# A new table of places for the mixer units among the feed-forward units

**Trace summary.** One profiled execution on the slowest core, in us unless ns is written; L12 is line 12 of the kernel. 1 busy time (PEld: TensorE's weight loads), 2 busy tenths in 40 slices (PEclk: granted clock), 3 DMA queues, 4 the chain that ended last, 5 costly groups with the idle time before them and its releaser, 6 DMA issues.

```text
span 3951.1 us, 65996 instructions; the slowest of 8 cores (3932.7 to 3951.1 us)
## 1 busy us (share of the span) xinstructions
PE 3852.2 (97%) x23536; PEld 2151.3 (54%) x23536; DVE 1996.1 (51%) x3976; ACT 1131.4 (29%) x2133; POOL 313.7 (8%) x538
## 2 busy tenths in 40 slices
PE   7999989999999999999999999999999999999998
PEld 4666545555555666566654454454445566564443
DVE  3444556553455566544454655544445566435344
ACT  3121422145431123233332211343324221442112
POOL 0000011000000100100000101000000001000000
PEclk9999999999999999999999999999999999999999
DMA  7777676847844456867756247734665437332443
GB/s 153 154 149 133 78 111 123 196 87 144 149 79 75 86 89 146 135 104 109 114 87 75 52 94 153 142 65 103 136 141 96 68 56 158 61 65 58 76 90 100
DMA packets 169528, 423.81 MB, mean 107 GB/s; under 512 B 82592, under 2 KB 93600, under 8 KB 150816
## 3 DMA queue, kind: packets, MB, share of 16 engines
q0 software_dynamic: 78752, 305.43, 48.0%
q1 hardware_dynamic: 90464, 114.18, 10.6%
HBM read 696.26 MB, written 65.92 MB: 193 GB/s over the span
## 4 chain that ended last, share of the span: by engine, by line
PE 93%; DMA 4%; DVE 1%; issue 1%; ACT 1%; POOL 0%; DVEq 0%; SPq 0%; ACTq 0%; POOLq 0%
PE ps L712 45%; PE ps L725 23%; PE ps L937 6%; PE ps L784 6%; PE ps L962 3%; PE ps L773 3%; DMA Ud<-mt 1%; DMA mring<-w_in 1%; PE ps L915 1%; PE ps L883 1%; PE ps L1025 1%; DMA xT<-x 1%; PE ps L698 1%; PE ps L992 1%; PE ps L688 1%; PE ps L1014 1%
## 5 line engine op out<-in xcount | busy, mean ns | idle before, releaser
L712 PE MATMUL ps<-hF,fring 128*128 128x352 bf16 (+2 forms) x10240 | 1890.3, 344 | 15.2 <-DVE hF L1391 13.2
L712 PEld LDWEIGHTS ps<-hF,fring 128*128 128x128 bf16 x10240 | 997.0, 98 | 836.1 <-issue 40.4
L1427 DVE TENSOR_TENSOR gT<-sg,ps 128x512 bf16<-128x512 f32 (+2 forms) x640 | 379.0, 593 | 1272.6 <-PE ps L712 1121.7
L1410 DVE SCALAR_TENSOR_TENSOR xT<-ps,xT 128x384 f32<-128x384 f32 (+2 forms) x1440 | 843.0, 596 | 314.2 <-PE ps L725 165.0
L725 PE MATMUL ps<-gT,fring 128*128 128x512 bf16 (+2 forms) x5120 | 944.4, 343 | 3.4 <-DVE xT L1410 3.4
L1124 ACT ACTIVATE sg<-ps 128x512 f32<-128x512 f32 (+2 forms) x640 | 332.6, 521 | 1507.7 <-PE ps L712 1501.2
L725 PEld LDWEIGHTS ps<-gT,fring 128*128 128x128 bf16 x5120 | 497.3, 98 | 409.5 <-issue 7.5
L784 PE MATMUL ps<-mring,hM 128*128 128x512 bf16 (+1 forms) x1088 | 255.3, 387 | 13.7 <-DMA mring<-w_in 11.5
L937 PE MATMUL ps<-hM,mring 128*128 128x352 bf16 (+2 forms) x1280 | 232.9, 342 | 0.0
L1072 ACT ACT_TABLE_LOAD x157 | 201.4, 1283 | 2.8
L937 PEld LDWEIGHTS ps<-hM,mring 128*128 128x128 bf16 x1280 | 125.0, 98 | 103.6 <-issue 0.5
(11 more groups left out here) (144 smaller groups left out, 2138.3 us busy)
## 6 DMA issues: line engine op xcount, KB each, us to landing
fring<-w1a POOLq DMA_DIRECT2D x64, 512.0 KB, 7.2
fring<-w3a POOLq DMA_DIRECT2D x64, 512.0 KB, 10.3
fring<-w2a POOLq DMA_DIRECT2D x64, 512.0 KB, 8.0
fring<-w1b POOLq DMA_DIRECT2D x64, 512.0 KB, 6.4
fring<-w3b POOLq DMA_DIRECT2D x64, 512.0 KB, 8.8
fring<-w2b POOLq DMA_DIRECT2D x64, 512.0 KB, 7.0
mring<-Td SPq DMA_DIRECT2D x26, 1024.0 KB, 6.8
mring<-w_in POOLq DMA_DIRECT2D x24, 1024.0 KB, 12.1
```

The lines of the kernel that those rows point to most:

```text
L712: q = mm(PF[key][:, 0:w], lhsT=self.wk(dd)[:, k, c0:c0 + 128], rhs=hF[:, k, o:o + w], start=(k == 0), stop=(k == 7))
L1410: q = stt(out=xT[:, dc, x0:x0 + w], in0=P[key][:, 0:w], scalar=scale, in1=xT[:, dc, x0:x0 + w], op0=ALU.mult, op1=ALU.add)
L1427: tt_(out=self.gT[:, fc, o:o + w], in0=self.sg[n % 2][:, 0:w], in1=PF[key][:, 0:w], op=ALU.mult).then_inc(*T.up("gT", (s, g, fc, t), frees ...
```

**Starting point.**

| what | before |
| --- | --- |
| median of 3 runs | 3947.38 us |
| profiled execution | 3952.95 us |
| its span, slowest core | 3951.1 us (the cores: 3932.7 to 3951.1) |
| TensorE busy | 3852.2 us, 97% |
| VectorE / ScalarE / GpSimd busy | 1996.1 / 1131.4 / 313.7 us |
| mean granted TensorE clock, that core | 0.986 |
| chain that ended last | TensorE 93%, DMA 4%, VectorE 1%, issue 1%, ScalarE 1% |

**Computes.**

```python
def trunk_layer(x, ...):
    x = x + 0.5 * swiglu(rmsnorm(x, g_ffn1), w1a, w3a, w2a)
    h = rmsnorm(x, g_mix)
    proj = h @ w_in
    c_a, c_g, r_q, r_k, r_v, r_g = jnp.split(proj, cuts, axis=-1)
    conv_out, new_buf = conv_mixer(c_a, c_g, conv_buf, conv_w, conv_b, conv_ln_g, conv_ln_b)
    ret_out, new_s = retention_mixer(r_q, r_k, r_v, r_g, pos, ret_s, ret_gn_g)
    x = x + jnp.concatenate([conv_out, ret_out], axis=-1) @ w_out
    x = x + cross_attn(rmsnorm(x, g_ca), mem_k, mem_v, w_cq, w_co)
    x = x + 0.5 * swiglu(rmsnorm(x, g_ffn2), w1b, w3b, w2b)
    return x, new_buf, new_s
# swiglu(h, w1, w3, w2) = (silu(h @ w1) * (h @ w3)) @ w2; D_MODEL 1024, D_FF 4096
# retention: 4 heads of 128, chunks of 128 tokens, each from the state that the one before left
```

**Modification.** All strings of `PLACES` (for the memory keys and values, then the mixers layer by layer and part by part) have other digits. A digit is the number of feed-forward units that go ahead of one mixer unit. There are 995 digits as before and they add up to 1060 as before; the order of the mixer units among themselves and of the feed-forward units among themselves stays. Nothing else in the file is touched. In layer 0, part A, the stretch from the last GLU unit to the scores of the first chunk was (a number with a plus is that many feed-forward units)

```diff
--- before.py
+++ after.py
@@ -334,19 +334,19 @@
 DIGITS = "0123456789abcdefghijklmnopqrstuvwxyzABCDEFGHIJKLMNOPQRSTUVWXYZ"
 
 PLACES = (
-    "n62350ca5490007115g370i620",
-    "e31111120000020001010001000014000010100000110000000010000000100000000100010000020100000100101000100000020000000000000000"
-    "010000010000000001121104110010110000110111000000020002000100100000010000001100001101011002000000201001010000010100001001"
-    "01000000001000010100101001101010000010000101001101000000011106116",
-    "085020443021100000020305200101011446400000021218103500035010222000200027011012000010109820391010428400015221010201000001"
-    "510720411811d22200111000b07222102041140d3612052",
-    "521131001010010020212002001030100210000000103100000200100000101000100100020120010000003011011100100020210000101100101010"
-    "000200200030202200201013400001111000112132000000101030000300000110000000001211001101010111032000301211310030101104111001"
-    "01001102020010002100015000011100211001010104001011102100231106116",
-    "143213003001001101170001000100001111000110100101003100100000110100011151310000400011002016110010300000100301020028000000"
-    "00011020011401110011100111240500122121002201061",
-    "402302i3o10cb01",
-    "l110000000",
+    "l62550i3780412930ba035803d",
+    "c31103002000101001010000100000700000100001000000000100010000010010000100000000010000000010010000010101010000100000010000"
+    "010000010010000101111102110001020000100120000000020101010100000001000000100100101101101001100000111000010000010100000001"
+    "01001000011000010010101100011000000110100000102001000000011104127",
+    "14312117000010010036010000015050043773101710110000002001201250360000002b030000020020160219612130516010200120023103010006"
+    "4342111326537001101360001704703c310403002104691",
+    "430304501000030001010210010003301000101000100030000100100110100040001300100000020010000010010000110201112110101000301000"
+    "100010000110012020213101200000220000100231000100000003000210001000310000001210002101020200300000400111011013110120031000"
+    "01002002001010031100000123212000212020200002000104021100113202570",
+    "161020520003101000006000000100000020100000020200110012010000020010000020100000110a20021024100010210000201700030022100000"
+    "00421101010220102005000111212900111101003101061",
+    "7001000ah0cdt61",
+    "7010000000",
 )
 
 
```

**Forecast.** TensorE was taken to bound the kernel, busy 3852.2 of 3951.1 us, with 57 us idle in the middle; 3.5 + 9 + 10 - 5 + 2 = 19.5 us off 3947.4 gave about 3928 us, range 3904 to 3958 us.

**After the run.** Change in run time: -0.33%.

The changed kernel is a little faster: the ratio of its times to those of the kernel before is 0.9967, with a 95% interval from 0.9953 to 0.9981, clear of the noise and well within 2%. Many executions of both kernels ran with one die (four of the eight cores) or both at a lower clock all along (up to 4695.1 us), so all comparisons here use the other executions, and the other die where only one was lower. The medians compared are 3940.9 us before (five runs) and 3929.1 us after (three); taken on the plain 3946.5 us median of before, the ratio gives about 3933 us. The profiled execution took 3927.59 us (before 3952.95).

The account below looks back on a forecast made before the run.

Parts of the forecast that it names:

- TensorE's idle time in the middle as the bound of the gain: TensorE outside 0 to 50 and 3900 to 3951 us: all the change can give back is part of 57 us idle.
- The start and the end: 0 to 50 and 3900 to 3951 us, 26.3 and 15.2 us idle: hold no moved mixer units, and stay.
- a gain of 2%: Whole kernel: faster by over 2% would need 79 us, more than the middle has idle; chance 0.02.
- The clock term: Slice with the longest wait, granted clock 0.83: the clock should come back a little, 2 us.
- w_in loads, 9 us of 11.5 to go: Before part A's first v and gate projection, 7 units (before 5) in layer 0, 6 (before 4) in layer 1: 9 us.
- 3.5 us off the wait behind the GLU store: Layer 0's first score matrices, 11.7 us wait: 7 feed-forward units ahead instead of 6 take off some 3.5 us.
- 10 us of the small waits back, 5 us of new ones: Other 30 us, in waits of 5 us or less: a third, 10 us, comes back, against about 5 us new.

**Why the prediction was right in its time and what it had wrong.**

The main cause of the 22.4 us that the mean span of the cores fell by (3941.6 to 3919.2 us; 3934.2 to 3917.5 us when both kernels were traced again) is that TensorE, on which the kernel hangs, lost less time in two ways when its feed-forward units were spread differently. Its idle time fell from 99.7 to 88.7 us, and what it lost while busy at the lower clock fell from 30.9 to 21.4 us. In the repetition the idle time fell from 93.4 to 89.4 us and the clock loss from 30.9 to 19.1 us, so the clock is the steadier and there the larger half. The ratio of the slowest cores was 0.9967 (0.9953 to 0.9981) and 0.9961 (0.9944 to 0.9978).

- **TensorE's idle time in the middle as the bound of the gain.** The forecast took 98.9 us of idle time, 57 us of them between the first and the last 50 us, and said that all gain must come out of those. The start and the end did stay within about 1 us, although a few units move in them too (28.7 us and 15.3 us idle up to 100 us and behind 3840 us, then 29.6 and 15.6 us), and a gain of 2% was out of reach. But the bound left out about half of the gain: 30.9 us lay in busy time, as clock. A busy share of 97% does not say that the engine runs at its full clock.
- **The clock term, put at 2 us, was mis-sized: it was 9.5 us, and 11.8 us in the repetition.** It was laid to the slice with the long wait (0.83 granted between 500 and 550 us), and of the 4.1 us between 460 and 600 us 1.7 us came back. The largest clock loss is at the sample group's state products (600 to 760 us, 12.9 us of the 30.9), products with 4 columns in a row, during which TensorE counts as busy and the clock goes to its lower level. The new table puts 5 feed-forward units into that run where the old one had 2, and spaces the run of layer 1 more evenly: the clock loss of the two runs went from 14.6 to 10.5 us, and from 16.0 to 8.7 us in the repetition. That is 4.1 of the 9.5 us, and 7.3 of the 11.8 us; the rest lies in smaller pieces over the other stretches, which no run took apart. With the new digits in only one part of the table, the clock loss of layer 0's run was 7.6 us with new digits there and 13.1 us with old ones. That units inside the runs hold the clock up was shown by taking them all out of the two runs of the new table: clock losses of 17.5 us in layer 0 and 16.0 us in layer 1, against 7.6 and 0.0 us with them on the same chip, with about 0.5 us more idle time each, and a mean span of 3961.8 us. By the Trainium skill (TensorE: Matmul & The Clock Gate, "What's actually happening"), the clock has two levels, 1.2 and 2.4 GHz, and "activity releases the throttle". The traces agree on the two levels (0.50 and 1.00 granted), and show that an engine the profile calls fully busy (20.00 of 20 us) can still fall to the lower one.
- **w_in loads, 9 us of 11.5 to go: the mechanism was right.** More units between the last GLU unit and the first v and gate projection cover the loads: the wait fell from 6.9 to 0.4 us in the mean of the cores, and from 5.9 to 0.1 us in the repetition. The size was read off the slowest core, which had 11.5 us where others had 0 to 13.5: 6.5 and 5.8 us went, not 9.
- **3.5 us off the wait behind the GLU store: not shown.** The step counted units (6 to 7) between the store's issue and the scores that need its buffer. The wait fell from 6.8 to 4.3 us in the mean, but rose from 5.9 to 6.0 us in the repetition, and lay between 0.4 and 13.1 us from core to core before. Cores with the same list differ in when the store lands, and by more than the 3.5 us of one unit.
- **10 us of the small waits back, 5 us of new ones: the net was half of it.** All waits together fell from 81.4 to 70.0 us; without the two above that is 2.4 us, not 5. Cache loads gave 3.0 us, VectorE's adds 2.5 us, a norm 2.0 us, the convolution's output 1.4 us; new came 1.7 us behind VectorE's GLU, 1.8 us behind its rotation of q and k, 1.4 us behind the normed input of the feed-forward. The q projection now follows the last GLU unit at once. With only the two retention starts changed in the old table, the w_in wait was 0, but the wait for VectorE's GLU was 9.4 us (on a chip where all kernels lost 22 us or more in this stretch, and where this wait was 4.7 us with the old digits), and the mean span fell by 2.9 +- 1.9 us.
- **The sum.** 19.5 us was forecast, 3928 us; the ratio gives 13 us off the median of before (3946.5 us), and the profiled execution took 3927.59 us. The time came out close partly by luck: too small a clock term stood beside a store term that did not hold and a w_in term sized on the slowest core.
- **One half of the table or all of it.** With new digits for layer 0, part A, alone the mean span fell by 7.0 +- 1.1 us, with all others alone by 10.2 +- 1.2 us; all together brought 18.4 us on another chip. The two parts add up to 17.2 us, so neither needs the other for its share. Pieces that small come from many places, 15.0 and 14.8 us of them between 600 and 3600 us. The stretch from 460 to 600 us varied most: the new digits brought 5.6 and 1.2 us there in the two pairs, and on the chip of the halves they lost 2.1 us more than the old ones. With the old digits that stretch loses 8 us more on one chip than on another; GLU stores landed later there (VectorE waited 13.5 us for them, against 8.3 us), and why they did was not settled.

**What to carry to other kernels.**

For a change of order, add up TensorE's idle time and its busy time times one minus the granted clock, stretch by stretch and over all cores; a single core's waits behind small transfers vary by 13 us here and mislead. Here the runs of 4-column products cost clock as well as time: with a full-width unit after every 8 or 16 of them it stayed at 1.00 in layer 1, and without any it fell to 0.50. When a wait is moved, look at what the neighbour then waits for.

**What the runs showed of the hardware that was not expected.**

- TensorE fell to the lower clock while the profile had it busy 20.00 of 20 us, in a run of 4-column f32 products; the 16 of them that took 1.84 us at full clock took 3.57 us there, and the wide products behind them were slow until it rose again (31 products of 512 columns in 8.46 us, where they take 6.85 to 7.07 us at full clock).
- The same stretch (460 to 600 us) lost 14.7 and 18.6 us with the old table in two series and 22.4 us in a third, with the same digits in it, while the stretches behind 1060 us repeated within 1.3 us between the old tables and, apart from 2060 to 2200 us, within 0.2 us between the new ones (the kernel without units between the state products left aside).
- TensorE's wait for one copy, which itself waits for a store of 80 KB, differed between 0.4 and 13.1 us among eight cores that run the same program.
